# Gate and up weights laid out in 16 KB runs per partition

**Trace summary.** The page is one execution under the profiler, slowest core; times in us unless marked ns, Lnnn a source line. Parts: engine busy times, 40 slices in busy tenths (PEclk is TensorE's granted clock), DMA queues, the critical chain, the costliest instruction groups (busy, mean ns, idle before and its releaser), DMA issues. The chain is left out here.

```text
span 2434.2 us, 37009 instructions
## 1 busy us (share of the span) xinstructions
PE 1922.7 (79%) x12206; PEld 1175.1 (48%) x12207; DVE 849.6 (35%) x2087; ACT 382.8 (16%) x961; POOL 159.1 (7%) x210
## 2 busy tenths in 40 slices
PE   5999998499899988960877777777777777778771
PEld 4455488377567874450434444444343443434430
DVE  2211210477445772136222222222232322233225
ACT  1100000177444661110000000000000000000002
POOL 0200000123111110002000000000000000000003
PEclk8999999599796999975988888888898888989885
DMA  6845100235545532044799999999999999999976
GB/s 222 289 158 170 69 18 17 58 80 166 155 115 139 138 102 93 0 152 165 286 381 385 381 386 379 343 371 374 341 326 368 369 378 366 330 324 335 365 287 216
DMA packets 256129, 583.96 MB, mean 240 GB/s; under 512 B 19388, under 2 KB 48164, under 8 KB 256036
## 3 DMA queue, kind: packets, MB, share of 16 engines
q1 hardware_dynamic: 219144, 483.59, 57.3%
q0 software_dynamic: 16416, 60.89, 6.8%
q10 hardware_dynamic: 20480, 38.29, 4.9%
HBM read 518.95 MB, written 63.77 MB: 239 GB/s over the span
## 5 line engine op out<-in xcount | busy, mean ns | idle before, releaser
L1181 PE MATMUL bank<-wd,act_t 128*64 128x512 f32 x880 | 277.3, 787 | 28.9 <-ACT act_t L1214 14.2
L1146 PE MATMUL bank<-ident,xe 128*128 128x128 f32 x292 | 65.2, 372 | 284.9 <-DMA xe<-slots_in 284.9
L1192 DVE TENSOR_TENSOR xe_mid<-bank,gain_half 128x512 f32<-128x512 f32 x55 | 38.0, 692 | 638.0 <-PE bank L1146 638.0
L350 PE MATMUL bank<-x,win 128*128 128x512 f32 x480 | 209.2, 593 | 1.9 <-ACT x L387 1.9
L1198 ACT ACTIVATE act_h<-bank 128x256 f32<-128x256 f32 (+1 forms) x64 | 26.4, 413 | 1167.4 <-PE bank L1162 473.3
L1162 PE MATMUL bank<-wg,xe_t 128*64 128x256 f32 x1760 | 200.7, 380 | 3.6 <-DMA wu<-in_exp_w_up 2.0
L1162 PE MATMUL bank<-wu,xe_t 128*64 128x256 f32 x1760 | 200.1, 379 | 0.0
L1146 PEld LDWEIGHTS bank<-ident,xe 128*128 128x128 f32 x292 | 44.6, 186 | 298.7 <-DMA xe<-slots_in 298.1
L1181 PEld LDWEIGHTS bank<-wd,act_t 128*64 128x64 f32 x880 | 85.7, 182 | 189.6 <-issue 189.6
L1162 PEld LDWEIGHTS bank<-wg,xe_t 128*64 128x64 f32 x1760 | 138.3, 137 | 80.1 <-issue 34.5
L1162 PEld LDWEIGHTS bank<-wu,xe_t 128*64 128x64 f32 x1760 | 139.9, 137 | 50.1
(11 more groups left out here) (292 smaller groups left out, 2062.4 us busy)
## 6 DMA issues: line engine op xcount, KB each, us to landing
wg<-in_exp_w_gate SPq DMA_DIRECT2D x64, 2048.0 KB, 11.2
wu<-in_exp_w_up SPq DMA_DIRECT2D x64, 2048.0 KB, 16.1
wd<-in_exp_w_down SPq DMA_DIRECT2D x64, 2048.0 KB, 12.7
ada<-in_ada_w SPq DMA_DIRECT2D x24, 1024.0 KB, 6.0
slots_out<-zeros POOLq DMA_DIRECT2D x32, 512.0 KB, 7.3
qk_rows<-xt POOLq DMA_DIRECT2D x28, 512.0 KB, 3.6
xe<-slots_in ACTq DMA_DIRECT2D x110, 128.0 KB, 6.0
slots_out<-oe ACTq DMA_DIRECT2D x110, 128.0 KB, 5.7
```

The source lines that it names most:

```text
L350: mm = pe.matmul(bank[:, 4 + i % 2, :], win[:, k, c0:c0 + P], ht[:, k, half * 512:half * 512 + 512], start=(k == 0), stop=(k == DC - 1))
L1146: mm = pe.transpose(rows_t[:, k * P:(k + 1) * P], xe[buf][:, k * P:(k + 1) * P], ident[:, :])
L1181: mm = pe.matmul(bank[half * HB:(half + 1) * HB, DOWN, :], flat[:, at:at + HB], w, **ends)
```

**Starting point.**

| what | value |
|---|---|
| time, median of 3 runs | 2439.38 us (2437.58 to 2440.52) |
| span of the profiled execution | 2434.2 us |
| TensorE busy | 1922.7 us (79%) |
| VectorE busy | 849.6 us (35%) |
| ScalarE busy | 382.8 us (16%) |
| DMA queue q1 (SyncE's) | 219144 packets, 483.59 MB, 57.3% of 16 engines |
| DMA, all queues | 256129 packets, 583.96 MB, 256036 of them under 8 KB |
| issue to landing, median | wg 11.2 us, wu 16.1 us, wd 12.7 us |

**Task.**

```python
h = rms_norm(x, norm_moe_g[l]) * (1 + sc_m) + sh_m
x = x + g_m * moe_ffn(h, router_w, router_b, exp_w_gate[l], exp_w_up[l], exp_w_down[l])
...
def moe_ffn(h, router_w, router_b, w_gate, w_up, w_down):
    ...
    aff = jax.nn.sigmoid(hf.astype(f32) @ router_w.astype(f32))
    ...
    def expert_rows(args):
        xb, e = args
        return (jax.nn.silu(xb @ w_gate[e]) * (xb @ w_up[e])) @ w_down[e]
```

**Change tried.** Row 8p + k of w_gate and w_up (instead of row 128k + p) goes to chunk k of partition p, so each partition reads 8 neighbouring rows. Everything that meets these weights in a product follows: the router weights have the same order, the normalised rows xn are written with their columns permuted to match (so that slots_in holds permuted rows), and gain and shift are brought to the new order by a transpose, a store to DRAM and a load, in the stage that compresses keys and values. w_down is as before.

```diff
-                link(dve.tensor_scalar(gain_moe[:, :], mod_cols[:, 32:40], 1.0, None, ALU.add))
-                link(dve.tensor_tensor(gain_moe[:, :], gain_moe[:, :], param_cols[:, 56:64], ALU.mult))
+                link(dve.tensor_copy(moe_cols[:, 0, :], mod_cols[:, 24:32]))
+                link(dve.tensor_scalar(moe_cols[:, 1, :], mod_cols[:, 32:40], 1.0, None, ALU.add))
+                link(dve.tensor_tensor(moe_cols[:, 1, :], moe_cols[:, 1, :], param_cols[:, 56:64], ALU.mult))
...
+                sp.wait_ge(s_moe_t, 2)
+                sp.dma_start(moe_rows.rearrange("s (k p) -> (s k) p", p=P), moe_turned[:, :]).then_inc(s_moe_st, 16)
+                sp.wait_ge(s_moe_st, 16)
+                sp.dma_start(moe_perm[:, :, :], moe_rows.rearrange("s (p k) -> p s k", k=DC)).then_inc(s_moe_ld, 16)
+                sp.wait_ge(s_moe_ld, 16)
                 sp.wait_ge(s_cum, 1)
...
                 pe.transpose(bank[0:64, 0, 0:64], pos_rows[:, :], ident[0:64, 0:64]).then_inc(s_post, 1)
+                pe.transpose(bank[0:2 * DC, 1, 0:P], moe_cols[:, :, :].rearrange("p s k -> p (s k)"), ident[:, :]).then_inc(s_moe_t, 1)
...
+                dve.wait_ge(s_moe_t, 1)
+                dve.tensor_copy(moe_turned[:, :], bank[0:2 * DC, 1, 0:P]).then_inc(s_moe_t, 1)
...
-        gate_v = exp_w_gate[0].rearrange("e (k p) f -> e p k f", p=P)
-        up_v = exp_w_up[0].rearrange("e (k p) f -> e p k f", p=P)
+        gate_v = exp_w_gate[0].rearrange("e (p k) f -> e p k f", k=DC)
+        up_v = exp_w_up[0].rearrange("e (p k) f -> e p k f", k=DC)
         down_v = exp_w_down[0].rearrange("e (k p) d -> e p k d", p=P)
...
-                sp.dma_start(rw[:, :, :], router_w.rearrange("(k p) e -> p k e", p=P)).then_inc(s_ld4, 16)
+                sp.dma_start(rw[:, :, :], router_w.rearrange("(p k) e -> p k e", k=DC)).then_inc(s_ld4, 16)
...
-                    dve.tensor_scalar(xn[:, t, :], x1[:, t, :], rs_moe[:, 2, t:t + 1], None, ALU.mult).then_inc(s_xn4, 1)
+                    dve.tensor_scalar(xn[:, t, :].rearrange("p (k q) -> p k q", k=DC), x1[:, t, :].rearrange("p (q k) -> p k q", k=DC),
+                                      rs_moe[:, 2, t:t + 1], None, ALU.mult).then_inc(s_xn4, 1)
...
-            gain, shift = (gain_moe[:, :], mod_cols[:, 24:32]) if full else (gain_half[:, :], shift_half[:, :])
+            gain, shift = (moe_perm[:, 1, :], moe_perm[:, 0, :]) if full else (gain_half[:, :], shift_half[:, :])
```

More of the change, by code:

```diff
@@ L117, in build @@
     slots_in = dram("slots_in", [IN_ROWS, D])
+    moe_rows = dram("moe_rows", [2, D])
     slots_out = dram("slots_out", [OUT_ROWS, D])
@@ L137, in build @@
         gain_attn = sb("gain_attn", [P, 8])
-        gain_moe = sb("gain_moe", [P, 8])
+        moe_cols = sb("moe_cols", [P, 2, DC])
+        moe_perm = sb("moe_perm", [P, 2, DC])
         param_cols = sb("param_cols", [P, 72])
@@ L529, in build @@
         w1 = cp("w1", [P, 32, P])
+        moe_turned = cp("moe_turned", [2 * DC, P])
         pos_rows = cp("pos_rows", [64, HD])
@@ L558, in build @@
         s_cumst = sem("s_cumst")
+        s_moe_t = sem("s_moe_t")
+        s_moe_st = sem("s_moe_st")
+        s_moe_ld = sem("s_moe_ld")
         with nc.Block() as block:
@@ L982, in _ @@
                     act.wait_ge(s_tr4, n + 1)
-                    act.activation(h2_t[:, k, g * 512:g * 512 + 512], bank[:, 0, :], ACT.Identity, bias=mod_cols[:, 24 + k:25 + k],
-                                   scale=gain_moe[:, k:k + 1]).then_inc(s_h_a, 1)
+                    act.activation(h2_t[:, k, g * 512:g * 512 + 512], bank[:, 0, :], ACT.Identity, bias=moe_perm[:, 0, k:k + 1],
+                                   scale=moe_perm[:, 1, k:k + 1]).then_inc(s_h_a, 1)
                 act.wait_ge(s_log, 1)
@@ L1002, in _ @@
                     dve.wait_ge(s_tr4, m + 1)
-                    dve.tensor_scalar(h2_t[:, k, g * 512:g * 512 + 512], bank[:, 1, :], gain_moe[:, k:k + 1],
-                                      mod_cols[:, 24 + k:25 + k], ALU.mult, ALU.add).then_inc(s_h_v, 1)
+                    dve.tensor_scalar(h2_t[:, k, g * 512:g * 512 + 512], bank[:, 1, :], moe_perm[:, 1, k:k + 1],
+                                      moe_perm[:, 0, k:k + 1], ALU.mult, ALU.add).then_inc(s_h_v, 1)
                 dve.wait_ge(s_sig, 1)
@@ L1375, in _ @@
                 apart = lambda ap: ap.rearrange("p (h j) -> p h j", h=2)
-                link(dve.tensor_copy(side_by_side(gain_half[:, :]), apart(gain_moe[:, :])))
-                link(dve.tensor_copy(side_by_side(shift_half[:, :]), apart(mod_cols[:, 24:32])))
+                link(dve.tensor_copy(side_by_side(gain_half[:, :]), apart(moe_perm[:, 1, :])))
+                link(dve.tensor_copy(side_by_side(shift_half[:, :]), apart(moe_perm[:, 0, :])))
                 for h in range(2):
```

**Effect.** Change in run time: +1.4%.

The kernel became slower: 2481.44 us (median of 4 runs, 2465.57 to 2490.61) against 2439.95 us. The ratio is 1.0142, with an interval from 1.0091 to 1.0193. The profiled execution spans 2478.3 us, 44.1 us more than the one before.

A forecast was written before the change was run, and what follows sets the result against it. The prediction took weight bytes and the expert loop's chain of small steps to set a step together. From 2439.95 us it counted 50 us gained by faster weights and about 4 given back: 2393 us, range 2325 to 2490.

The forecast's parts named there:

- the gain of 50 us for faster weights: Expert loop: gate and up weights in 16 KB runs save 0.7 to 1.2 us a step, counted as 50 us.
- a second limit: Expert loop: store of the output, load of xe, transposes and down product set a step together with the bytes.
- The rate of long packets: Gate and up loads: 16 KB costs about 600 ns on one engine, or 437 GB/s, against 387 at 2 KB.
- The prediction's other case: Expert loop: short xe and store packets wait behind long runs, net 1.5 us a step, about 2530 us; slower: chance 0.25.
- The give-back of about 4 us: Outside the expert products: eight strided normalisations, perhaps double 753 ns each, and SyncE's small store and load cost about 4 us.

The follow-up runs named there:

- the fastest run: The changed kernel with the load of xe issued a step early and behind the copy of act_t: 2333.18 us, ratio 0.9582.

**Why the prediction was wrong.**

- **Forecast: faster, 2393 us, 2325 to 2490; measured 2481.44 us against 2439.95, so the direction was wrong.** The main cause is that each step of the expert loop waits for a short transfer, the gathered rows xe, and not for weights, and that 16 KB packets beside it make this wait longer. TensorE's wait for xe rose from 284.9 to 313.6 us, 28.7 us, and the loop, from its first gate product to its last down product, grew by 27.4 us; 18.0 us of that lie between the end of the issue of xe's load and the first transpose of xe. With padding that cut the packets back to 2 KB, and everything else of the change left in, the kernel took 2438.48 us and the wait was 279.3 us; with 4 KB packets it took 2455.04 us and the wait was 295.3 us.

- **The step that failed is the gain of 50 us for faster weights.** The prediction worked out 0.7 to 1.2 us a step, 45 to 77 us over 64 experts, "if the DMA rate is what binds". It saw a second limit, the loop of small steps with the load of xe in it, counted the 50 us all the same, and let the slower transfer of xe stand as a risk with a chance of 0.25. DMA engines that were busy in nearly every slice were read as a limit. They were near one (375 GB/s from 1250 to 1700 us, against 380 GB/s in the same stretch once the load of xe was out of the chain), but TensorE had waited 2.0 us for weights in the whole kernel: weights that come earlier shorten no wait. After the change the DMA share fell from 1.03 and 0.98 to 0.93 and 0.92, and two slices of 1 us moved 49 and 25 GB/s, since the next load is only issued when the loop comes to it.

- **The rate of long packets was sized nearly right.** Forecast were about 600 ns and 437 GB/s for 16 KB, drawn out from 387 GB/s for 2 KB and 414 GB/s for 4 KB; measured were 613 ns (median), or 428 GB/s on 16 engines, against 377 and 405 for 2 and 4 KB before. (The stretch read as 381 to 401 GB/s also has a slice of 350; the mean of its eleven slices is still 387.) The Trainium skill's page "DMA: Bandwidth & Descriptors", section "Where 436 GB/s comes from", puts the ceiling of the SBUF ports at 435 GB/s, and the 428 GB/s agree with that. A gain of that size is there too, but only where something waits for the weights; that it comes to the forecast 50 us is partly luck, as it was forecast for another order of the loads. With the load of xe issued a step early and behind the copy of act_t, the kernel with short packets took 2386.17 us and the one with 16 KB packets 2333.18 us, 53 us less, and TensorE waited for w_up (172.8 + 31.7 us with short packets, 127.5 + 12.9 us with long ones).

- **The risk was named and is what happened, but its size was about three times too large.** The prediction's other case was that the short packets of xe and of the store wait behind long ones, 1.5 us a step net of the faster weights, for 2530 us. The chain that sets a step (store of the output, load of xe, transposes, down product), added up over 62 steps, grew by 27.2 us, or 0.44 us a step. For the experts with at most 64 rows, the time from the end of the load's issue to the first transpose was 6.11 us on average before (standard deviation 0.76 over 54 steps) and 6.39 us after (1.68): 0.28 us more. What xe meets differs from step to step. In the changed kernel, where the packets of the weight queue filled under 0.8 of the engines' time between issue and landing, the later half of xe landed 5.07 us after the end of its issue (39 steps); where they filled 0.8 or more, 8.29 us (15 steps). Before, it was 5.63 us (39 steps) and 6.04 us (15 steps). So the median landing on the page even fell, from 6.0 to 5.5 us, while TensorE's wait rose. This compares steps and does not change one thing alone. But with the load of xe issued a step early and ahead of the copy of act_t, the weight packets filled over 0.8 of the time in all 54 steps, and there xe landed after 6.25 us with 2 KB packets and after 10.08 us with 16 KB; with the load behind the copy, after 6.19 and 7.76 us. So the price depends on what else is in flight: 3.8 and 1.6 us where the weight queue is kept full, 0.28 us on average in the changed kernel, where most steps find gaps in it.

- **Why xe comes later beside long packets.** The trace shows how much, not how one engine takes turns. The Trainium skill's page "DMA: Bandwidth & Descriptors", section "Queues, rings and completion order", says that each DMA engine goes round the queues that have work and changes only at packet boundaries. If what the profile counts as a packet is what the Trainium skill calls one, a 2 KB packet of xe can by that rule wait for a whole packet of weights, 613 ns instead of 87; the waits of 279.3, 295.3 and 313.6 us with weight packets of 2, 4 and 16 KB and the landings above agree with it. Part of the growth of 27.2 us in 62 steps, 5.2 us, lies elsewhere, between the store's issue and the end of the load's issue on ScalarE: the issue of one half of the store took 575 ns on average against 534, and at most 1586 against 617. Why is not shown. A run with the order of the queues changed was not tried, so the rule itself stays the Trainium skill's.

- **The give-back of about 4 us, for a strided normalisation and a small store and load, was nearly right, and it was not all that lay ahead of the loop.** The normalisation took 1146 ns instead of 753, not double, and the eight of them end 3.1 us later (10.16 against 7.02 us after the router's load is issued). The page "SBUF — State Buffer" of the Trainium skill, section "Door 1: The DMA port swizzle", ties full rate to accesses that stay in a line of 16 bytes, that is up to 4 float32; the reads here step by 8, and the trace agrees. The store and load of gain and shift land in 1.6 to 2.9 us each and delayed nothing: attention's first products started at 472.9 us, against 474.0 before. The rest of the 17.4 us that the profiled run had lost at the loop's start looks like scatter between executions: with the change the loop began between 1161.5 and 1173.7 us in five profiles, without it between 1156.1 and 1166.5 us in three. The attention stage, with the same code, issued its last product of queries and keys 8.1 us later, at a granted clock of 0.86 against 0.88. Over all eight profiles it took 423.0 to 424.1 us in four and 431.1 to 432.5 us in four, and kernels with and without the change stand in both groups. The clock alone does not sort them: one of the short ones has 0.86 too. The router's products took 397 ns each against 340, at 0.60 against 0.70 while they ran; in the other runs, with and without the change, they took between 324 and 379 ns. The medians take such scatter out in part.

- **What stays open.** The loop with the change and 2 KB packets was 10.6 us shorter in its profile than the loop before. Nearly all of it, 10.3 us, lies between the end of the load's issue and the first transpose. Whether the new order of the rows in DRAM helps a little or the two profiles differ by chance was not settled, so the price of the long packets in the loop is 27 us by one comparison and 38 by the other; the ratio of the whole kernels, 0.9989 with an interval that holds 1, shows no difference.

**What to carry to other kernels.**

Ask of a busy DMA engine whether anything waits for what it brings: if the wait column names another, shorter transfer, a higher rate of the bulk stream buys nothing, and longer packets can make that transfer later. Take the short transfer out of the chain first (issue it a step earlier, behind what the next product needs from the same engine), and lengthen the runs then: here 16 KB runs cost 41 us in the old order and gained 53 us in the new one, where the load of xe came a step earlier and behind the copy of act_t. When a wait has been moved, look for where it went, as with the 194 us that turned up behind ScalarE's issue work.

**What the hardware showed beyond the expectations.**

- In this kernel the price of long packets for a neighbour is a wider spread more than a later median: in the loop each half of xe landed between 4.1 and 8.7 us after its issue before, and between 3.2 and 12.2 us with 16 KB packets, while the page's median fell from 6.0 to 5.5 us.
- The packet size of the other queue counts where that queue is full: in the changed kernel xe landed 5.07 us after its issue with room and 8.29 us where weight packets filled 0.8 or more of the time; with 2 KB packets the two were 5.63 and 6.04 us.
- On ScalarE, issuing the two halves of xe took 1.2 us, but with the reads of the row's start and size into registers before and after it the copy behind stood some 4 us (222.8 us in 56 steps), against 1 us without the load in front (60.8 us in 60): issue work on a compute engine has a price where a product waits for it.
- Less waiting went with a better granted clock: 0.861 to 0.873 in the four executions of the changed kernel, 0.876 to 0.893 in the four of the fastest run, with the same products.
